# Interleaving the hybrid mixer's attention tiles one slot behind its projections, and moving the pool channels' projections into the same schedule

**Profile.** The page is one execution under the profiler, slowest core; times in us unless marked ns, Lnnn a source line. Parts: engine busy times, 40 slices in busy tenths (PEclk is TensorE's granted clock), DMA queues, the critical chain, the costliest instruction groups (busy, mean ns, idle before and its releaser), DMA issues.

```text
span 3761.8 us, 45179 instructions; the slowest of 8 cores (3753.3 to 3761.8 us)
## 1 busy us (share of the span) xinstructions
PE 3541.1 (94%) x17256; PEld 1669.5 (44%) x17256; DVE 1477.7 (39%) x2309; ACT 591.2 (16%) x1031; POOL 339.3 (9%) x643
## 2 busy tenths in 40 slices
PE   7999999999989999999999878774999999999996
PEld 3444444444445445454454344432444444444442
DVE  5535323225572222222223654454653323233236
ACT  3000000001341001011011222220551000000011
POOL 0001000110011011001110000000001000110001
PEclk9999999999999999999999999997999999999998
DMA  6545354556968568567576432212325344553457
GB/s 156 86 78 96 52 83 71 85 93 115 176 112 143 93 102 145 83 106 126 85 123 110 77 60 53 45 29 38 90 60 98 49 84 70 84 96 53 80 84 168
DMA packets 140066, 342.14 MB, mean 91 GB/s; under 512 B 32464, under 2 KB 44880, under 8 KB 139600
## 3 DMA queue, kind: packets, MB, share of 16 engines
q0 software_dynamic: 91376, 291.41, 47.4%
q1 hardware_dynamic: 48480, 47.84, 4.3%
HBM read 606.19 MB, written 20.19 MB: 167 GB/s over the span
## 4 chain that ended last, share of the span: by engine, by line
PE 91%; DVE 5%; issue 1%; DMA 1%; ACT 1%; SPq 0%; DVEq 0%; POOL 0%; ACTq 0%; POOLq 0%
PE ps L523 57%; PE ps L563 24%; PE ps L467 5%; PE ps L699 1%; PE ps L500 1%; PE ps L509 1%; DVE den L1288 1%; PE ps L574 1%; DMA HB<-xT_oth 1%; DVE HB L1392 1%; PE ps L646 1%; DMA wfm<-w1gu 0%; DVE RS L974 0%; DVE vts L1237 0%; PE ps L659 0%
## 5 line engine op out<-in xcount | busy, mean ns | idle before, releaser
L523 PE MATMUL ps<-XN,wfm 128*128 128x512 bf16 (+1 forms) x10096 | 2219.3, 381 | 28.1 <-DVE XN L980 15.5
L523 PEld LDWEIGHTS ps<-XN,wfm 128*128 128x128 bf16 x10096 | 988.0, 99 | 1208.0 <-issue 80.8
L563 PE MATMUL ps<-actb,wd 128*128 128x512 bf16 x4224 | 913.6, 379 | 0.0
L563 PEld LDWEIGHTS ps<-actb,wd 128*128 128x128 bf16 x4224 | 413.2, 98 | 498.4
L795 ACT ACTIVATE sg<-sg 128x512 f32<-128x512 f32 x264 | 166.2, 630 | 2221.5 <-DVE sg L1023 2221.5
L1051 DVE SCALAR_TENSOR_TENSOR HB<-ps,HB 128x512 f32<-128x512 f32 x384 | 265.6, 692 | 537.3 <-PE ps L563 537.3
L1031 DVE TENSOR_TENSOR sg<-sg,ps 128x512 f32<-128x512 f32 x264 | 181.5, 688 | 611.3 <-PE ps L523 596.1
L1023 DVE TENSOR_TENSOR sg<-ps,RS 128x512 f32<-128x512 f32 x264 | 182.4, 691 | 600.5 <-PE ps L523 599.6
L1035 DVE TENSOR_TENSOR actb<-sg,RS 128x512 bf16<-128x512 f32 x264 | 182.7, 692 | 28.6 <-DVE sg L1031 1.4
L1411 POOL DMA_DIRECT2D wfm<-w1gu x176 | 93.5, 534 | 1001.2 <-PE ps L523 930.3
L742 ACT ACTIVATE sqg<-HB 128x512 f32<-128x512 f32 x210 | 131.5, 629 | 206.7 <-DVE HB L1051 157.0
(11 more groups left out here) (157 smaller groups left out, 1451.2 us busy)
## 6 DMA issues: line engine op xcount, KB each, us to landing
wfm<-w1gu POOLq DMA_DIRECT2D x176, 512.0 KB, 6.6
wd<-w1d POOLq DMA_DIRECT2D x128, 352.0 KB, 5.1
wfm<-w2gu POOLq DMA_DIRECT2D x88, 512.0 KB, 5.6
wfm<-win POOLq DMA_DIRECT2D x68, 512.0 KB, 7.4
wd<-w2d POOLq DMA_DIRECT2D x80, 352.0 KB, 5.8
HB<-xT_oth SPq DMA_DIRECT2D x16, 512.0 KB, 15.9
HB<-xT_own SPq DMA_DIRECT2D x32, 256.0 KB, 6.6
wfm<-wck POOLq DMA_DIRECT2D x16, 512.0 KB, 9.3
```

The source lines that it names most:

```text
L523: ins = nc.tensor.matmul(ps[:, 0:w], wt[:, k, :], XN[:, k, hf * 512:hf * 512 + w], start=k == 0, stop=k == KC - 1)
L563: ins = nc.tensor.matmul(ps[:], wd[:, j, :], ACTB[j][:, hs(hf)], start=j == 0, stop=j == G - 1)
```

**Starting point.**

- time, median of 3 runs: 3764.0 us (3761.93 to 3978.44)
- time of the profiled execution: 3762.97 us
- its span on the slowest core (core 1): 3761.8 us; all cores 3753.3 to 3761.8 us
- TensorE (PE) busy: 3541.1 us, 94% of the span
- VectorE (DVE) busy: 1477.7 us, 39%
- ScalarE (ACT) busy: 591.2 us, 16%
- mean granted TensorE clock: 0.974 of full
- chain of waits that ended last: PE 91%, DVE 5%, issue 1%, DMA 1%, ACT 1%
- DMA: 342.14 MB, mean 91 GB/s

**Computes.**

```python
def hybrid_mixer(u, positions, w_in, pool_w, pool_scale, w_out):   # D_MODEL = 2048
    z = u @ w_in                       # [pool 512 | q 1536 | k 1536 | v 1536]
    u_pool = z[..., :POOL_WIDTH]
    q, k, v = ...                      # 12 heads of 128; q and k then go through rope
    for g, (window, dil) in enumerate(((128, 1), (512, 4), (2048, 16))):
        sl = slice(g * 4, (g + 1) * 4)             # 4 heads in each dilation group
        o, l = dilated_window_attention(q[:, :, sl], k[:, :, sl], v[:, :, sl], window, dil)
        outs.append(o); lses.append(l)
    wts = jax.nn.softmax(jnp.stack(lses, axis=0), axis=0)
    attn = jnp.sum(wts[..., None] * outs, axis=0)  # head j of the three groups is merged
    pool = multiscale_pool(u_pool, pool_w, pool_scale)
    return jnp.concatenate([pool, attn], axis=-1) @ w_out

def multiscale_pool(u, pool_w, pool_scale):        # windows 2, 4, 8, 16; 128 channels each
    # means over a centred window, minus the token; then y = pooled @ pool_w per group,
    # times pool_scale
```

**Modification.** The order of the mixer is now made of slots. A slot is one projection piece, then a value transposition of the slot before, up to two value steps of tiles whose scores stand in an earlier slot, one or two score steps, the rope of this slot's piece, and one step from a list of extra work. Score buffers (PT) grow from two to four, the numerator and the denominator of a tile share one PSUM bank out of two and one buffer ND, so they are added by one instruction, and the third group runs in four tiles of half the width instead of two. The merge is cut into four steps of half a width, taken one in a slot. The pool's eight projection pieces follow the last v piece as slots of the same schedule; each pair's sums are issued in three steps after it and before the next pair's evacuation, and its small matmul a slot or more later. The barrier before the pool is gone: its weights are loaded in the first head. The output projection takes six banks in place of two, does the first token half of four output tiles first, and orders its eight parts so that the pool's last two groups and the last head come last. Buffers are laid out anew, so that the pool's stand beside the attention's.

```diff
--- before.py
+++ after.py
-def att_steps(j, g):
-    tiles = 8 if g < 2 else 2
-    steps = []
-    for t in range(tiles):
-        steps.append(('score', j, g, t))
-        if t:
-            steps.append(('value', j, g, t - 1))
-    steps.append(('value', j, g, tiles - 1))
-    if g == 2:
-        steps.append(('merge', j))
-    return steps
+ATT = [(j, g, t) for j in range(4) for g in range(3) for t in range(8 if g < 2 else 4)]
+NPT = 4
 
 
 def mixer_order():
 
-    held = []
+    pieces = []
     for j in range(4):
         for g in range(3):
-            rate = max(1, (len(held) + 5) // 6)
-            swaps = []
-            for kind in 'qkv':
-                for hf in range(2):
-                    yield (kind, j, g, hf)
-                    yield from swaps
-                    swaps = []
-                    yield from held[:rate]
-                    held = held[rate:]
-                    if kind != 'v':
-                        swaps.append(('swap', kind, j, g, hf))
-            yield from held
-            yield ('vt', j, g)
-            held = att_steps(j, g)
-    yield from held
+            pieces += [(kind, j, g, hf) for kind in 'qkv' for hf in range(2)]
+    pieces += [('u', g, hf) for g in range(4) for hf in range(2)]
+    ready, scored, vt, held, extra, pw = [], [], [], [], [], []
+    made = {}
+    slot = 0
+    while pieces or ready or scored or vt or extra or pw:
+        slot += 1
+        swap, new = None, []
+        if pieces:
+            st = pieces.pop(0)
+            if st[0] == 'u':
+                yield from [e for e in extra if e[0] == 'pool']
+                extra = [e for e in extra if e[0] != 'pool']
+            yield st
+            if st[0] in 'qk':
+                swap = ('swap',) + st
+            elif st[0] == 'v':
+                if st[3] == 1:
+                    new = [a for a in ATT if a[:2] == st[1:3]]
+                    held.append(st[1:3])
+            elif st[2] == 1:
+                extra += [('pool', st[1], n) for n in range(3)]
+                pw.append(st[1])
+        for key in vt:
+            yield ('vt',) + key
+            made[key] = slot
+        vt, held = held, []
+        ripe = [a for a in scored if made.get(a[:2], slot) < slot]
+        for a in ripe[:2]:
+            yield ('value',) + a
+            scored.remove(a)
+            if a[1:] == (2, 3):
+                extra = [('merge', a[0], n) for n in range(4)] + extra
+        many = 2 if len(ready) > 5 or not pieces or (slot % 3 == 0 and len(ready) > 2) else 1
+        for a in ready[:min(many, NPT - len(scored))]:
+            yield ('score',) + a
+            scored.append(a)
+            ready = ready[1:]
+        if swap:
+            yield swap
+        for _ in range(1 if pieces else 2):
+            if extra:
+                yield extra.pop(0)
+        if pw and not any(e[:2] == ('pool', pw[0]) for e in extra) and made.get(('pool', pw[0]), slot) < slot:
+            yield ('pw', pw.pop(0))
+        for g in pw:
+            if not any(e[:2] == ('pool', g) for e in extra):
+                made.setdefault(('pool', g), slot)
+        ready += new
+
+
+WO_ORDER = [(oc, hf) for hf in range(2) for oc in range(4)] + [(oc, hf) for oc in range(4, KC) for hf in range(2)]
+WO_PARTS = (0, 1, 4, 5, 6, 2, 3, 7)
 
 
...
+    ND = sb("nd", [128, 2, NT], F32)
+    PT = [sb("pt%d" % i, [128, 384], BF16) for i in range(NPT)]
...
-        rings = {'A': [0, 1, 6], 'B': [2, 3], 'C': [4, 5], 'F': list(range(8)), 'O': list(range(7)), 'X': list(range(6)), 'T': [6, 7]}
+        turn = {'A': 0, 'N': 0, 'S': 0, 'G': 0, 'F': 0, 'O': 0, 'X': 0, 'T': 0}
+        rings = {'A': [0, 1, 2], 'S': [3, 4], 'N': [5, 6], 'G': [0, 1, 2, 5, 6, 7], 'F': list(range(8)), 'O': list(range(7)), 'X': list(range(6)), 'T': [6, 7]}
...
-                project_x(st, 'A', wt, 'mixw', hf)
+                project_x(st, 'A' if (j, g) != (0, 0) else 'G', wt, 'mixw', hf)
...
-                p = PT[att_index[j, g, t] % 2]
+                p = PT[att_index[j, g, t] % NPT]
                 pe.wait_ge(dve_done, dve_done.at(('pt', j, g, t)))
                 pe.wait_ge(act_done, act_done.at(('vtc', j, g)))
                 pe.wait_ge(vo_in[g], vo_in[g].at(j))
-                po = open_bank(('num', j, g, t), 2)
...
+                po = next_bank(('nd', j, g, t), 'N')
+                for a in range(2):
+                    for n, v in enumerate(vals):
+                        at = a * 128 if g < 2 else a * 256 + n * 64
+                        ins = nc.tensor.matmul(po[:, at:at + qw], v if a == 0 else ONB[:], p[:, n * qw:(n + 1) * qw],
+                                               start=n == 0 or g == 2, stop=n == nk - 1 or g == 2)
+                ins.then_inc(pe_done.h, pe_done.up(('nd', j, g, t)))
+            elif st[0] == 'pw':
+                g = st[1]
+                for hf in range(2):
+                    pe.wait_ge(pw_in, pw_in.at('pw'))
+                    pe.wait_ge(dve_done, dve_done.at(('pl', g)))
+                    ps = next_bank(('pw', g, hf), 'A')
+                    nc.tensor.matmul(ps[:], PW[:, g, :], PL[:, hs(hf)], start=True, stop=True).then_inc(
+                        pe_done.h, pe_done.up(('pw', g, hf)))
         end('att')
 
...
+        wo, last = {}, {}
+        for oc, hf in WO_ORDER:
+            if hf == 0:
+                wo[oc] = weights()
+                last[oc] = loads[0] - 1
+            ps = next_bank(('wo', oc, hf), 'X')
+            for n, k in enumerate(WO_PARTS):
+                if k < 4:
+                    pe.wait_ge(act_done, act_done.at(('ccp', k, 1)))
+                else:
+                    pe.wait_ge(dve_done, dve_done.at(('cca', k - 4, hf)))
+                ins = nc.tensor.matmul(ps[:], wo[oc][:, k, :], joined(k, hf), start=n == 0, stop=n == 7)
+            ins.then_inc(pe_done.h, pe_done.up(('wo', oc, hf)))
+            if hf == 1:
+                pe_done.also(('wfm', last[oc]))
         end('mix')
...
-                    act.wait_ge(dve_done, dve_done.at(('cca', j - 1)))
-                act.wait_ge(pe_done, pe_done.at(('num', j, g, t)))
-                nc.scalar.copy(out=tile_ap(NUM[:], 0, t), in_=PS[2][:, 0:128]).then_inc(
-                    act_done.h, act_done.up(('num', j, g, t)))
-                emptied['num', j, g, t] = ('act', act_done.n)
+                    act.wait_ge(dve_done, dve_done.at(('cca', j - 1, t // 4)))
+                act.wait_ge(pe_done, pe_done.at(('nd', j, g, t)))
+                nc.scalar.copy(out=merged(ND[:], 0, t), in_=PS[bank_of['nd', j, g, t]][:, 0:256].rearrange(
+                    "p (a q) -> p a q", a=2)).then_inc(act_done.h, act_done.up(('nd0', j, t)))
+                emptied['nd', j, g, t] = ('act', act_done.n)
+            elif st[0] == 'pw':
+                g = st[1]
+                if g == 2:
+                    act.wait_ge(dve_done, dve_done.at(('rope', 'k', 3, 2, 1)))
+                for hf in range(2):
+                    act.wait_ge(pe_done, pe_done.at(('pw', g, hf)))
+                    nc.scalar.activation(out=pooled(g, hf), in_=PS[bank_of['pw', g, hf]][:], func=AF.Copy,
+                                         scale=PSC[:, g:g + 1]).then_inc(act_done.h, act_done.up(('ccp', g, hf)))
+                    emptied['pw', g, hf] = ('act', act_done.n)
...
+        def pool_sums(g, n):
+
+            W_ = NT + 16
+            cur = B4 if g % 2 else A1
+            if n == 0:
+                V.tensor_copy(out=UP[:, NT + 8:NT + 16], in_=UPH[:, g, :]).then_inc(dve_done.h, dve_done.up('halo1'))
+                own()
+                V.scalar_tensor_tensor(out=A1[:, 1:W_], in0=UP[:, 0:W_ - 1], scalar=CST[:, 2:3], in1=UP[:, 1:W_],
+                                       op0=ALU.mult, op1=ALU.add).then_inc(dve_done.h, dve_done.up('sum2'))
+                own()
+                V.scalar_tensor_tensor(out=A1[:, 1:W_ - 1], in0=UP[:, 2:W_], scalar=CST[:, 3:4], in1=A1[:, 1:W_ - 1],
+                                       op0=ALU.mult, op1=ALU.add).then_inc(dve_done.h, dve_done.up('sum2'))
+            elif n == 1:
...
+            else:
+                if g:
+                    dve.wait_ge(pe_done, pe_done.at(('pw', g - 1, 1)))
+                own()
+                V.scalar_tensor_tensor(out=PL[:], in0=cur[:, 8:NT + 8], scalar=1.0 / (2, 4, 8, 16)[g],
+                                       in1=UP[:, 8:NT + 8], op0=ALU.mult, op1=ALU.subtract).then_inc(
+                    dve_done.h, dve_done.up(('pl', g)))
...
-                if i >= 2:
-                    dve.wait_ge(pe_done, pe_done.at(('denn', i - 2)))
+                if i >= NPT:
+                    dve.wait_ge(pe_done, pe_done.at(('ndn', i - NPT)))
                 dve.wait_ge(act_done, act_done.at(('pex', j, g, t)))
-                V.tensor_tensor(out=PT[i % 2][:, 0:w], in0=PEX[i % 2][:, 0:w], in1=MSK[:, mcol:mcol + w],
+                V.tensor_tensor(out=PT[i % NPT][:, 0:w], in0=PEX[i % 2][:, 0:w], in1=MSK[:, mcol:mcol + w],
```

(145 more changed lines are left out.)

103 lines of the change are left out of this document (27 added, 76 removed).

**Forecast.** TensorE, busy for 94% of the span, was taken to bound the kernel. About 160 us at stake, less 35 us that stay, gave 125 us, with a few more 129: 3764 - 129 = 3635 us, range 3598 to 3682 us.

**Effect.** Change in run time: -3.7%.

| | before | after |
|---|---|---|
| time, median of 10 runs | 3764.12 us | 3624.63 us |
| profiled execution | 3762.97 us | span 3623.6 us on its slowest core (core 4) |
| mean granted TensorE clock, slowest core | 0.974 | 0.984 |
| TensorE busy, share of the span | 94% | 96% |

The ratio is 0.9631 (95% interval 0.962 to 0.9642): 139.5 us, 3.7%, faster. In some executions the cores of one die ran at a lower granted clock and took longer; the times in this document, those of the experiments too, are taken from executions, or from a die, without that.

The account below looks back on a forecast made before the run.

Parts of the forecast that it names:

- TensorE's waits in the mixer are the thing to win: Mixer, 2060 to 2720 us: TensorE's matmuls waited on VectorE again and again, 121.9 us in all.
- five items: Mixer waits: values 37.2 us, value transposes 28.2, stage's start 8.0, pool's weight load 18.7, pool sums 29.8.
- smaller waits and a faster output projection: Beyond the main 125 us, a few more us saved, taking the total to 129 us.
- VectorE's backlog after the last pool piece costs 20 us: Before the output projection: last head's merge and pool sums leave VectorE behind, an estimated 20 us of wait staying.
- Merges of the first three heads cost 15 us: Attention: merges delay masks and bank releases, three heads at about 5 us, 15 us left for it.
- The low clock costs 38.5 us, and all of it comes back: Mixer: slower projection and pool matmuls at the fallen clock, about 31 + 7.5 us, counted among the stakes.
- The sum: Whole kernel: 160 - 35 = 125 us saved, and a few more: 3764 - 129 = 3635 us.
- A projection piece between a tile's scores and its values: Attention: a piece of 16 matmuls, 3.5 us, placed between scores and values, against 37.2 us of wait before values.
- the change of banks: Attention: two value banks instead of two dedicated ones, named among reasons TensorE might keep stopping, giving 3700 us.
- The way to the other side, 3700 us: Mixer: merges and banks keep TensorE stopping each slot, clock stays low; 3700 us, chance of within 2% 0.07.

**Why the prediction was right.**

The forecast was 3635 us; the kernel took 3624.6 us, against 3764.1 us before. The cause of the gain is that TensorE waits 110 us less in the mixer, and then also runs more of it at the full clock. Cut out from the statistics matmuls to the output projection, the stage fell from 511.9 to 371.7 us, 140.1 us: idle time from 141.2 to 31.0 us, and 30.0 us less for the same matmuls. With the attention's old order and the pool's old place put back into the changed kernel, and all its new buffers and banks kept, it took 3709.9 us: the two orders are 85.3 us of the gain, the larger part, and the rest does not need them. With parts put back, the gain divides like this:

| put back into the changed kernel | costs | waits that return |
|---|---|---|
| the attention's order | 48.2 us | 25.3 us before transposes, 17.7 us before values, slower matmuls |
| of it, the transposes alone | 20.5 us | 20.0 us before transposes, where 3.4 us had been |
| the pool's place | 40.8 us | 30.2 us for its sums, 16.3 us for its weights |
| both orders | 85.3 us | nearly the sum of the two |
| beside both, one value bank in place of two | 31.7 us | 27.2 us for the bank's evacuation |
| alone, three banks for the first pieces | 7.4 us | 8.0 us at the stage's start |

85.3 + 31.7 + 7.4 = 124.4 of 139.5 us. The three are measured on different kernels, so that the sum is an estimate. About 15 us stay unassigned, among the four score buffers, the fused addition, the third group in four tiles, the merge in halves and the pool's banks, none of which was tried alone. The output projection's new order gave nothing: it took 56.9 us before and 56.8 us after.

Point by point:

- *TensorE's waits in the mixer are the thing to win, 121.9 us of them in the rows used.* Right: the same five items fell to 24.4 us (4.5, 3.2, 3.4 and 13.3 us), by 97.5 us. But 5.5 us of them were waits for ScalarE to empty a bank, and not for VectorE. For smaller waits and a faster output projection together the sum had 4 us. The waits that it had left out, most of them for the denominators' bank and for the copies of the third group's transposes, fell from 19.3 to 6.6 us, by 12.7 us; the output projection gave nothing.
- *VectorE's backlog after the last pool piece costs 20 us.* Measured 13.3 us before the last pool matmuls, 4.5 us before a pool projection and 1.1 us at the output projection, 18.9 us. The 4.5 us and part of the 13.3 us are the halves of the last head's merge, 3.35 us each, that stand ahead of an evacuation in VectorE's queue.
- *Merges of the first three heads cost 15 us.* This term was mis-sized, though its mechanism occurs: in each of these heads the second half's reciprocal of 3.35 us stood in VectorE's queue ahead of a mask product, and TensorE waited 1.0 to 1.1 us for that product, 3.2 us in all. The only other waits left in the attention are 5.3 us between the two halves of the third group's transposes, which share a bank, and 3.4 us before the first transposes.
- *The low clock costs 38.5 us, and all of it comes back.* Also mis-sized, the other way. The cost was worked out from group busy time by count, 0.243 us against 0.216 us for a projection matmul. But a group's busy time includes the tail of its last matmul, 0.379 us long at a pace of 0.216 us, while the next group already runs: a piece of 16 shows 3.62 us at full clock, which is 0.226 us each. Measured from start to start the projections fell from 298.4 us to about 273 us, by about 25 us, and all matmuls of the stage by 30.0 us. Of these about 23 us are the clock itself: TensorE worked 63.6 us at its low level before and 17.9 us after, 45.7 us less at half the speed.
- *The sum.* The forecast saved 86.9 us on the five items, 4 us on the small ones and 38.5 us on the clock, 129 us. Measured: 97.5, 12.7 and 30.0 us, 140.2 us. So it gained 19 us too little from waits and 8.5 us too much from the clock; that the time came out within 11 us of 3635 us owes something to luck, since these errors have opposite signs.
- *A projection piece between a tile's scores and its values is what removes the 37.2 us before values.* Only in part, and this step failed for half of them. Of those 37.2 us, 13.9 and 5.5 us were waits for the bank to be emptied, and with both old orders but two rotating banks they were gone. The forecast had named the change of banks as a danger. It was a gain of 31.7 us in the old order; what it is worth in the new one was not tried.
- *The way to the other side, 3700 us: stops in each slot keep the clock low.* It did not occur. Over the stage the granted clock rose from 0.89 to 0.96. The mechanism behind it shows all the same: in the kernel before, the projection pieces that followed waits of 3.45 and 2.34 us took 4.92 and 5.30 us, where a piece at full clock takes 3.62 us. The Trainium skill says in "TensorE: Matmul & The Clock Gate", section "Part 1: The HAM clock gate", that the throttled state is the default and activity releases it; by that rule, the clock follows the waits, and the trace agrees: every run that brought waits back into the changed kernel also lost clock over the stage, down from 0.96 to 0.90 with both orders back.

For the full-clock pace, the same section of the same page of the Trainium skill gives 215.7 ns from start to start of a 512-column matmul, and the trace has 0.216 us.

**What to carry to other kernels.**

Where an engine-to-engine chain (score, exp, mask, value) stands inside a stream of independent matmuls, put one whole independent piece between its links, and give each link a second bank and buffer: in this mixer, the two orders gave 85 us, and a second value bank 32 us in the old order, and either is easily read as the other, since a wait is put down to the group that follows it. Before forecasting the gain of an order, split each row's idle time by its releaser: waits for data need distance, waits for an evacuation need a bank.

In a tail, look at what stands ahead of the last evacuation in the queue of the helper engine: here it was a 3.35 us reciprocal whose result is first used four output tiles into the output projection, while TensorE waited 13.3 us for sums behind that evacuation. Moving it was not tried.

When a low clock is priced by a group's busy time over its count, take the pace from start to start instead: with pieces of 16 matmuls the tail of the last one turns 0.216 us into 0.226 us.

**What the runs showed of the hardware.**

The slowdown after short waits is not small beside the waits: in the kernel before, the pieces behind waits of 3.45 and 2.34 us took 4.92 and 5.30 us in place of 3.62 us, so that such a wait cost 1.3 to 1.7 us more. Not every wait did: the piece behind one of 1.85 us, for a mask product at 2,190.9 us, took 3.62 us. Over the stage, 110 us less idle time went with 30 us less working time: about 23 us from the clock, and about 6.5 us from 40 fewer places where a matmul's tail of 0.16 us stands uncovered.

One addition of 128x256 float32 elements from PSUM into a strided buffer took 618 ns, where two of 128x128 had taken 381 and 385 ns. The Trainium skill says in "VectorE: DVE Perf Modes", section "Rules for kernel authors", "Minimize op *count*, not sems"; the trace agrees, but the saving is 148 ns a tile, and with both old orders and a single bank for the values TensorE still waited 27.2 us for the evacuation.
